# Prefix norm: the weight product moves from GpSimd to ScalarE and VectorE, the root becomes log and exp, the first weight loads are issued later

**Profiler page.** The page is one execution under the profiler, slowest core; times in us unless marked ns, Lnnn a source line. Parts: engine busy times, 40 slices in busy tenths (PEclk is TensorE's granted clock), DMA queues, the critical chain, the costliest instruction groups (busy, mean ns, idle before and its releaser), DMA issues.

```text
span 2908.3 us, 44710 instructions; the slowest of 8 cores (2889.6 to 2908.3 us)
## 1 busy us (share of the span) xinstructions
PE 2627.9 (90%) x16693; PEld 1514.5 (52%) x16693; DVE 1484.2 (51%) x1957; ACT 964.5 (33%) x1934; POOL 190.8 (7%) x307
## 2 busy tenths in 40 slices
PE   6899999998778899788778789899999999999996
PEld 5455555554355565455445545455555555566663
DVE  7563666544356656444355533366666666611114
ACT  2361346532245555333334322222222222300001
POOL 5000000000000000000000000000000000000000
PEclk8899999999889999999889999999999999999998
DMA  9373564478854433578898767534434444155445
GB/s 238 62 164 53 118 134 90 69 199 225 226 128 93 88 87 83 143 217 227 238 218 190 187 155 172 135 70 72 77 70 70 70 72 74 35 123 93 102 82 159
DMA packets 129451, 371.46 MB, mean 128 GB/s; under 512 B 33316, under 2 KB 56492, under 8 KB 117054
## 3 DMA queue, kind: packets, MB, share of 16 engines
q0 software_dynamic: 42048, 152.37, 31.5%
q1 hardware_dynamic: 76534, 197.31, 22.0%
q10 hardware_dynamic: 10656, 18.91, 2.3%
HBM read 426.43 MB, written 94.46 MB: 179 GB/s over the span
## 4 chain that ended last, share of the span: by engine, by line
PE 72%; DMA 12%; DVE 8%; issue 3%; ACT 2%; SPq 1%; DVEq 0%; ACTq 0%
PE ps L512 38%; PE ps L1063 11%; PE ps L523 10%; DVE arena L1467 5%; DMA s_ssd<-arena 4%; PE ps L782 3%; DVE arena L1470 3%; PE ps L952 2%; DMA s_C<-arena 2%; DMA arena<-vsp 1%; PE ps L621 1%; DMA arena<-st_C 1%; DMA arena<-st_ssd 1%; DMA arena<-xfull 1%; DMA hms<-arena 1%
## 5 line engine op out<-in xcount | busy, mean ns | idle before, releaser
L512 PE MATMUL ps<-arena 128*128 128x512 bf16 (+3 forms) x6816 | 1133.6, 326 | 15.4 <-ACT arena L1415 12.0
L512 PEld LDWEIGHTS ps<-arena 128*128 128x128 bf16 x6816 | 572.7, 98 | 562.7 <-issue 29.2
L1470 DVE SCALAR_TENSOR_TENSOR arena<-arena,pps 128x1184 f32<-128x1184 f32 (+4 forms) x341 | 441.0, 1304 | 232.6 <-ACT arena L1428 82.0
L1467 DVE TENSOR_TENSOR arena<-arena 114x456 bf16<-114x456 f32 (+15 forms) x407 | 388.0, 974 | 320.4 <-ACT arena L1267 113.9
L523 PE MATMUL ps<-arena 128*114 128x512 bf16 (+2 forms) x2208 | 521.1, 388 | 3.8 <-ACT halo_s L1216 2.1
L523 PEld LDWEIGHTS ps<-arena 128*114 128x114 bf16 (+2 forms) x2208 | 285.4, 132 | 189.0 <-issue 22.4
L1467 DVE TENSOR_TENSOR arena<-arena,ps 128x384 f32<-128x384 f32 (+4 forms) x185 | 158.4, 870 | 377.6 <-PE ps L1063 235.5
L2066 POOL DMA_DIRECT2D arena<-wu x290 | 153.6, 530 | 2645.3 <-PE ps L512 1066.7
L1063 PE MATMUL ps<-arena 128*128 128x384 bf16 x1980 | 321.9, 326 | 0.0
L1467 DVE TENSOR_TENSOR arena<-ps,arena 128x1026 f32<-128x1026 f32 (+8 forms) x256 | 198.3, 804 | 223.5 <-PE ps L512 72.7
L1063 PEld LDWEIGHTS ps<-arena 128*128 128x128 bf16 x1980 | 193.7, 98 | 128.0
(11 more groups left out here) (243 smaller groups left out, 2010.5 us busy)
## 6 DMA issues: line engine op xcount, KB each, us to landing
arena<-wu POOLq DMA_DIRECT2D x290, 512.0 KB, 5.8
arena<-st_ssd SPq DMA_DIRECT2D x16, 1024.0 KB, 7.6
s_ssd<-arena SPq DMA_DIRECT2D x16, 1024.0 KB, 11.3
arena<-st_C SPq DMA_DIRECT2D x16, 1024.0 KB, 8.0
s_C<-arena SPq DMA_DIRECT2D x16, 1024.0 KB, 10.2
arena<-xres SPq DMA_DIRECT2D x16, 577.0 KB, 11.1
h1s<-arena SPq DMA_DIRECT2D x16, 577.0 KB, 10.5
arena<-h1s SPq DMA_DIRECT2D x16, 577.0 KB, 5.9
```

Of the source, the lines that this page charges most:

```text
L512: m = e.matmul(bank(b0 + si)[:, 0:n], lhsT=w[:, kc * 128:kc * 128 + 128], rhs=src[:, kc, o:o + n], start=kc == 0, stop=kc == KC - 1)
L1467: return e.tensor_tensor(out=out, in0=a, in1=b, op=op).then_inc(s_dve, dve(*ev))
L1470: return e.scalar_tensor_tensor(out=out, in0=a, scalar=s, in1=b, op0=op0, op1=op1).then_inc(s_dve, dve(*ev))
```

**Starting point.**

| what | before |
|---|---|
| device time, median of 3 | 2913.16 us |
| profiled execution, its own time | 2909.86 us |
| its span, slowest core (core 2) | 2908.3 us |
| spans of the 8 cores | 2889.6 to 2908.3 us |
| PE busy | 2627.9 us (90%) |
| DVE busy | 1484.2 us (51%) |
| ACT busy | 964.5 us (33%) |
| POOL busy | 190.8 us (7%) |
| start of the first large product of the prefix (PE, line 512) | 76.22 us |
| DMA engines busy, 0 to 69 us | share 0.9 and more from 2 us on |

**Computes.**

```python
def rmsnorm(x, w):
    xf = x.astype(jnp.float32)
    r = lax.rsqrt(jnp.mean(xf * xf, axis=-1, keepdims=True) + EPS)
    return (xf * r).astype(x.dtype) * w

u = rmsnorm(h, norm1_w) @ w_in        # D_MODEL = 2048
z, xBC, dt_raw, q, k, v, i_raw, f_raw, o_raw = jnp.split(u, IN_SPLITS, axis=-1)
```

**Patch.** For tiles 0 to 8: channel blocks 0 to 7 are multiplied by the weight on VectorE, in one product behind the addition of the squares; blocks 8 to 15 are multiplied on ScalarE, in eight activations that scale by the weight's column, behind the root of the tile before. The root and the reciprocal become ScalarE's Ln and Exp with scale -0.5, so VectorE's reciprocal is gone for these tiles. GpSimd multiplies nothing; it issues weight units 0 to 3 behind the squares of tiles 5 to 8, and the rest of the first ring directly behind them.

```diff
@@ ScalarE: nm_rt(i), and the new nm_sc(i)
-                e.activation(out=rbt[i % 2][:, 0:L], in_=bank(b)[:, 0:L], func=AF.Sqrt, bias=EPS).then_inc(s_act, act("nm_rt", i))
+                r_ = rbt[i % 2][:, 0:L]
+                if i < 9:
+                    e.activation(out=r_, in_=bank(b)[:, 0:L], func=AF.Ln, bias=EPS).then_inc(s_act, act())
+                    own()
+                    e.activation(out=r_, in_=r_, func=AF.Exp, scale=-0.5).then_inc(s_act, act("nm_rt", i))
+                else:
+                    e.activation(out=r_, in_=bank(b)[:, 0:L], func=AF.Sqrt, bias=EPS).then_inc(s_act, act("nm_rt", i))
+
+            def nm_sc(i):
+
+                for kc in range(8, 16):
+                    m = e.activation(out=xin_v(i)[:, kc, :], in_=xin_v(i)[:, kc, :], func=AF.Copy, scale=n1w[:, kc:kc + 1])
+                m.then_inc(s_act, act("nm_sc", i))
@@ ScalarE: the loop over the nine tiles
                 nm_sq(i)
                 if i:
                     nm_rt(i - 1)
+                else:
+                    e.wait_ge(s_par, at["params"])
+                own()
+                nm_sc(i)
@@ VectorE: nm_a(i) and nm_b(i)
                     tt(s_[:, 0:8 * L], s_[:, 0:8 * L], s_[:, 8 * L:16 * L], ALU.add, "nm_half", i)
+                    tt(x_[:, 0:8, :], x_[:, 0:8, :], n1w[:, 0:8].unsqueeze(2).to_broadcast([128, 8, L]), ALU.mult)
                     return
...
-                elif i < 9:
-                    e.wait_ge(s_pool, at["nm_w", i])
-                recip(rbt[i % 2][:, 0:L], rbt[i % 2][:, 0:L])
+                if i < 9:
+                    e.wait_ge(s_act, at["nm_sc", i])
+                else:
+                    recip(rbt[i % 2][:, 0:L], rbt[i % 2][:, 0:L])
...
+            e.wait_ge(s_par, at["params"])
             nm_a(0)
@@ GpSimd: the loop over the weight units
-                if k < 9:
-                    x_ = xin_v(k)
-                    e.wait_ge(s_act, at["nm_sq", k])
-                    e.tensor_tensor(out=x_, in0=x_, in1=n1w.unsqueeze(2).to_broadcast([128, KC, LP]), op=ALU.mult).then_inc(s_pool, pool("nm_w", k))
+                if k < 4:
+                    e.wait_ge(s_act, at["nm_sq", k + 5])
```

**Predicted.** VectorE was taken to pace the norm before the large products. Eight cycles falling from 6.5 to 5.2 us were to save 10 us, the start moving from 76 to near 64 us; forecast 2901 us, range 2888 to 2914.

**After the run.** The edit hardly moved the run time (-0.47%).

| what | before | after |
|---|---|---|
| device time, median of 17 runs each | 2912.96 us | 2896.14 us |
| ratio after to before | | 0.9953, 95% interval 0.9942 to 0.9963 |
| profiled execution, its own time | 2909.86 us | 2902.66 us |
| its span, slowest core | 2908.3 us (core 2) | 2901.1 us (core 6) |
| DVE, ACT, POOL busy | 1484.2, 964.5, 190.8 us | 1466.9, 986.5, 154.6 us |

A few runs of either kernel were disturbed and stand well above the rest; the ratio leaves them out, and it is the number to go by: 0.0047 x 2912.96 = 13.7 us, with 10.8 to 16.9 us by the interval. The two marks show where it arose. The large products start 76.7 - 64.3 = 12.4 us sooner, and 200 us further on the same 12.4 us stand between the kernels. So the gain is made in the norm of the nine tiles, and what follows is shifted; the 13.7 us of the time agree with that within their interval.

A forecast was written before the change was run, and what follows sets the result against it.

The forecast's parts named there:

- What the chain of waits hangs on: Norm before the large products: VectorE sets the pace, 6.3 us of about 6.5 us per tile; 4.3 us after the change.
- ScalarE would need 4 to 4.5 us and be no limit: Norm, per tile: square 1.75 us, Ln, Exp and eight short scalings on ScalarE; no limit while TensorE runs slowly.
- A mix of 5.2 us per tile: Norm's cycle after the change: between 6.0 us with TensorE slow and VectorE's 4.4 us with it quick, 5.2 us expected.
- 8 x (6.5 - 5.2) = 10 us: Norm of the prefix: eight cycles shortened from 6.5 to 5.2 us save 10 us; the last tile's tail nearly nothing.
- The transfers would change nothing: Inputs go ahead of weights, transfers busy until 69 us with the same sum; no lasting wait for weight units expected.
- The reciprocal: Norm, per tile: 0.87 us of VectorE's 6.3 us before the change, which takes it off VectorE.
- At most two table loads more: ScalarE's function tables: the change costs at most two extra loads of 1.3 us.
- the rival, three per tile: Square, Ln and Exp each reload their table on nine tiles: 35 us more less 10 saved, about 2938 us; no chance given.
- All behind shifts with the start: Large products start near 64 us instead of 76 us, and all behind them shifts, as TensorE is 90% busy.

**Why the prediction was right, and where its steps missed.**

The main cause of the gain, 13.7 us of 2913 us, is that GpSimd's nine products no longer block VectorE. The prefix's large products start at 64.3 us instead of 76.7 us (means of 8 cores), and the kernel takes 0.9953 of its time before. With nothing changed in the new kernel but nine such products put back on GpSimd, writing to memory that nobody else uses, and with no operation of the norm waiting for them, the start went to 87.2 us and the time to 1.0037 of that before. That is 22.9 us for the blocking in the new kernel. In the old one it added 20.1 us to VectorE's work (49.0 us for nine products and nine half additions that alone take 28.9 us), more than the whole gain; the new work on VectorE and ScalarE, the later first tile and the slow stretches of TensorE take the difference.

- **What the chain of waits hangs on.** The prediction said that VectorE sets the pace before the change, that its two operations are longer while GpSimd works, and that they would take 1.1 and 2.1 us alone. Measured: 1.12, 1.12 and 2.09 us, 4.34 us per tile where 4.3 us were predicted. Right. Its word "stretched" was loose: an operation of VectorE that meets GpSimd's stands still until that one ends. A half addition, 1.12 us alone, took 4.22 us and ended 1.0 us after GpSimd's product.
- **ScalarE would need 4 to 4.5 us and be no limit.** Missed. In the quick stretches of TensorE it needs 4.64 us per tile and is busy for 9.6 of 10 us, so the cycle there is ScalarE's and not VectorE's 4.4 us. The prediction gave its parts no sizes but the square's 1.75 us; measured are 1.74 us for the square, 0.24 us for Ln, 0.30 us for Exp and 2.37 us for the eight scalings, 0.30 us each. The Trainium skill's page "ScalarE: Activation LUTs", section "What ACT_TABLE_LOAD costs", gives an activation 186 ns + 0.833 ns per element + 93 ns for a scale that is read from a column in memory, less 93 ns of overlap from one to the next. As an estimate from that page, 116 elements take 376 ns each and eight in a row 2.36 us; the trace has 378 ns and 2.37 us.
- **A mix of 5.2 us per tile**, between TensorE's 6.0 us when slow and VectorE's 4.4 us when it is quick. Measured 5.26 us on the slowest core, 5.17 us over all. The size was right, and in part by luck: both ends were off, 5.7 us for the slow tile and ScalarE's 4.64 us for the quick one, in opposite directions. TensorE's slow pace was taken as given, with the remark that neither other engine is the limit then. With the weight product left out on both engines TensorE stayed quick, a tile took 3.3 us, and the start came 13.1 us earlier (51.2 us instead of 64.3 us). So the moved product costs as much as the change gained. As the rows read, ScalarE's 4.64 us make the quick TensorE wait, and it then falls to a granted clock of 0.50, where a tile takes 5.7 us. The Trainium skill's page "TensorE: Matmul & The Clock Gate", section "HAM oscillation — how this bites in real kernels", describes such a loop, in which the waits for transfers send the clock down again and again. The traces agree in kind, with other and far shorter waits than in the page's example: without ScalarE's half of the product, 1.0 us of waiting per tile for VectorE went before the fall.
- **8 x (6.5 - 5.2) = 10 us.** The prediction went on with 12 us all the same (76 to 64 us, 2913 to 2901 us) and named nothing for the other 2 us. The old cycle was 6.84 us, not 6.5 us, so the loop gave 12.7 us on the slowest cores and 13.4 us over all. Nothing was reckoned for the first tile, whose sum now starts 1.9 us later (13.64 us instead of 11.70 us; 1.4 us over all cores), as VectorE waits for the parameters before anything else. These misses nearly cancel, and that the start moved by 12.4 us, close to the 12 us of the forecast, is partly luck.
- **The transfers would change nothing.** Half right. No large product waits for a weight. But the later weights do bring something: with them issued as early as before, ScalarE waited 0.9 to 1.5 us for the inputs of each tile from the fifth on, and the start came 3.9 us later. The prediction counted no gain there. In the time the 3.9 us don't show clearly (0.9965 with 0.9949 to 0.9981).
- **The reciprocal.** It was counted within VectorE's sum. Put back together with the root, it moved the start by 2.1 us; by the time alone (0.9975 with 0.9956 to 0.9993) it can't be told from the change's own 0.9953.
- **At most two table loads more, and as the rival, three per tile.** There is none more. One load stands ahead of the first square, as before, and the one ahead of the exponential behind the norm is gone. The Trainium skill's page "ScalarE: Activation LUTs", section "Table sets: the hidden batching unit", says that one load serves Ln and then Exp, and this trace agrees.
- **All behind shifts with the start.** Right: 12.4 us at the start of the large products and 12.4 us at the last state copy 200 us later, 13.7 us in the time.

What stays open: how the 12.4 us divide. The blocking, the transfers and the reciprocal were each undone alone, in the new kernel, and give 22.9, 3.9 and 2.1 us there, which don't add up to the gain. The other way round, the old kernel with nothing changed but GpSimd's products gone, was not run. That TensorE falls because it waits is read from rows and not shown by a run of its own: with the product left out it hardly waits and stays quick, with the product or one half of it it waits and falls. A kernel that keeps it busy with idle products through the waits was not tried.

**What to carry to other kernels.**

An engine that blocks the pacing one costs more than its own work: look at the shortest and the longest duration of the same instruction, and if they differ by a factor, see which other engine is at work in the long ones. Work that is moved off such an engine has to fit under the cycle of each engine that takes it, and that of TensorE when it is quick; just above, TensorE waits, slows down, and a part of what was won is given back. The effect of taking out one half alone says little when several limits stand close together.

**What the runs showed of the hardware that was not expected.**

- A VectorE operation of two inputs that meets a GpSimd operation of the same kind is blocked, not slowed. In the kernel before, 53 of the 72 half additions of the 8 cores took 1.11 to 1.13 us and 19 took 4.20 to 4.21 us, and nothing lay between. The reciprocal, which reads one tensor, took 0.86 to 0.88 us in all 72 cases.
- The blocking goes both ways: GpSimd's product, 3.28 us at its shortest, took 5.21 us when VectorE's product of 2.09 us had begun 0.03 us ahead of it.
- Waits of about 1 us in a tile of 4.3 us were followed by TensorE's fall from 1.00 to 0.50 of the granted clock; the sum of 16 matmuls went from 2.04 to 3.77 us.
- At the start of the traces the granted clock is recorded as 1.00 although the sums take 3.5 to 3.8 us: until 28 us on core 6 of the kernel after, and until 44 us on core 2 of the kernel before. There the durations are to be read and not the clock.
